# Moving the modulation gate's loads and dot products from the score units to the value stage of a differential-attention layer

### What does this kernel compute?

```python
c_act = silu(c)                                   # (1, 2048)
mod = c_act @ ada_w + ada_b                       # (1, 3*2048): shift, scale, gate
h = rmsnorm(x, norm_g) * (1 + scale) + shift
q, k, v, g = split(h @ w_in)                      # 8 heads, two q/k maps per head
p = softmax(q k^T * dk**-0.5 - slopes * dist)     # causal, two maps
o = rmsnorm((p[0] - lam * p[1]) @ v, subln_g) * (1 - lam_init)
y = (o * silu(g)) @ w_out
x = x + gate * y                                  # the modulation gate, used only here
out = rmsnorm(x, final_g)
```

### What does the change do?

The gate's 16 loads and dots leave units 4 to 11. Each of the 16 value steps gets one dot, as the last VectorE instruction of its step, and one load two steps ahead, as the last of its step in the queue. The first two loads wait until the last attention block is combined, since the tiles now lie in the room of the scores. silu(c), c_row, moves to an address that stays free until then, and the room for raw w_v and w_out tiles is dealt out anew: four slots instead of five in the value stage, six in all as before. The row loads of x, for the key norms, stay in the first units, with the second buffer at another address. ScalarE's squares wait for the last dot, whose tile shares their room; the attention transposes no longer wait for the dots.

```diff
-RAW_SLOTS = 5
+RAW_SLOTS = 4
@@ UNIT_WORK: ("b", 0) and ("b", 1) are taken out @@
-GATE_DOTS = range(4, 12)
@@ buffers, offsets in KB @@
-    xr = [at("x_rows0", 36, [P, D]), at("x_rows1", 198, [P, D])]
+    xr = [at("x_rows0", 36, [P, D]), at("x_rows1", 52, [P, D])]
-    c_row = at("c_row", 52, [P, D])
+    c_row = at("c_row", 198, [P, D])
-    own_T = at("own_T", 198, [P, KT, P])
-    own_sq = at("own_sq", 198, [P, D])
+    own_T = at("own_T", 52, [P, KT, P])
+    own_sq = at("own_sq", 36, [P, D])
-    ada_g = [at("ada_gate0", 36, [P, D]), at("ada_gate1", 198, [P, D])]
+    ada_g = [at(f"ada_gate{i}", 116 + 8 * i, [P, D]) for i in range(2)]
-    wv_raw = [at(f"wv_raw{i}", kb, [P, D]) for i, kb in enumerate((166, 174, 182, 198, 76, 190))]
+    wv_raw = [at(f"wv_raw{i}", kb, [P, D]) for i, kb in enumerate((166, 174, 182, 76, 198, 190))]
@@ SyncE: load_ada_g @@
                 if d < 2:
 
-                    sp.wait_ge(key_ssq_ready, NKT)
-                    sp.wait_ge(rstd_ps, 2)
+                    sp.wait_ge(attn_ready, JB)
                 else:
                     sp.wait_ge(gate_dotted, d - 1)
@@ SyncE: load_wv @@
                 elif i == 3:
 
-                    sp.wait_ge(gate_dotted, KT)
-                elif i == 4:
-
                     sp.wait_ge(g_step, G_STEPS)
                 elif i == WIDEN:
 
+                    sp.wait_ge(gate_dotted, KT)
+                elif i == WIDEN + 1:
+
                     sp.wait_ge(t_lo_ready, KT)
                 else:
-                    sp.wait_ge(wv_lo_ready, i - RAW_SLOTS + (i < WIDEN))
+                    sp.wait_ge(wv_lo_ready, i - RAW_SLOTS + 1 - 2 * (i > WIDEN))
@@ SyncE: the order in the units and the value stage @@
-                if u == GATE_DOTS[0] - 1:
-                    load_ada_g(0)
-                    load_ada_g(1)
...
-                    if kind == "b" and 1 <= n < KT - 1:
-                        load_ada_g(n + 1)
...
             load_wv(3)
-            load_wv(4)
             load_wv(2)
+            load_ada_g(0)
+            load_ada_g(1)
             for d in range(KT):
                 if d + 2 < KT:
                     load_xc(d + 2)
                 load_wv(d + RAW_SLOTS)
+                if d + 2 < KT:
+                    load_ada_g(d + 2)
@@ ScalarE, ahead of the squares of o @@
+            act.wait_ge(gate_dotted, KT)
@@ VectorE, in the units @@
-                    elif kind == "b":
-                        gate_dot(n)
...
-                if u == GATE_DOTS[-1]:
-                    dve.wait_ge(gate_dotted, KT)
-                    nc.vector.tensor_tensor(gate_cols[:], mod_dot[:, 2, :], cols[:, 2, :], ALU.add).then_inc(gate_cols_ready, 1)
@@ VectorE, in the value stage @@
                 if 1 <= d < KT - 1:
                     split_xc_lo(d + 1)
+                if d < KT:
+                    gate_dot(d)
+                if d == KT - 1:
+                    dve.wait_ge(gate_dotted, KT)
+                    nc.vector.tensor_tensor(gate_cols[:], mod_dot[:, 2, :], cols[:, 2, :], ALU.add).then_inc(gate_cols_ready, 1)
@@ TensorE, ahead of the attention transposes @@
-                        pe.wait_ge(gate_dotted, KT)
```

More of the change, by code:

```diff
@@ L50 @@
 JB_ORDER = (7, 0, 6, 1, 5, 2, 4, 3)
-UNIT_WORK = (("s", 0), ("g", 0), ("x", 0), ("q", 0), ("s", 1), ("s", 2), ("d", 0), ("x", 1), ("q", 1), ("b", 0), ("g", 1), ("r", 0), ("s", 3), ("s", 4), ("x", 2),
-             ("q", 2), ("r", 1), ("g", 2), ("s", 5), ("x", 3), ("b", 1), ("s", 6), ("h", 0), ("q", 3), ("g", 3), ("l", 0), ("s", 7))
+UNIT_WORK = (("s", 0), ("g", 0), ("x", 0), ("q", 0), ("s", 1), ("s", 2), ("d", 0), ("x", 1), ("q", 1), ("g", 1), ("r", 0), ("s", 3), ("s", 4), ("x", 2),
+             ("q", 2), ("r", 1), ("g", 2), ("s", 5), ("x", 3), ("s", 6), ("h", 0), ("q", 3), ("g", 3), ("l", 0), ("s", 7))
 X_UNIT = 4
@@ L238, in build_program @@
     xc_loaded = [sem(f"xc_loaded{i}") for i in range(2)]
-    wv_loaded = [sem(f"wv_loaded{i}") for i in range(RAW_SLOTS + 1)]
+    wv_loaded = [sem(f"wv_loaded{i}") for i in range(RAW_SLOTS + 2)]
     xr_loaded = [sem(f"xr_loaded{i}") for i in range(2)]
@@ L306, in raw_slot @@
     def raw_slot(i):
-        slots = [e % RAW_SLOTS for e in range(WIDEN)] + [RAW_SLOTS]
+        slots = [e % RAW_SLOTS for e in range(WIDEN)] + [RAW_SLOTS, RAW_SLOTS + 1]
         while len(slots) <= i:
-            slots.append(slots[len(slots) - RAW_SLOTS - 1])
+            slots.append(slots[len(slots) - RAW_SLOTS - 2])
         return slots[i], slots[:i].count(slots[i])
@@ L327, in in_unit @@
                 yield kind, i
-            elif kind == "b" and u in GATE_DOTS:
-                yield kind, 2 * (u - GATE_DOTS[0]) + i
     with es, nc.Block() as block:
```

### What did one profiled run look like?

How to read it: one execution, slowest core, us unless ns; L and a number is a source line. 1 busy time by engine, 2 the same in 40 slices (tenths; PEclk the granted TensorE clock), 3 DMA queues, 4 the chain that set the end, 5 groups by cost and what they waited for, 6 DMA issues and landing times.

```text
span 744.9 us, 8659 instructions; the slowest of 8 cores (735.3 to 744.9 us)
## 1 busy us (share of the span) xinstructions
PE 619.9 (83%) x3304; PEld 536.3 (72%) x3304; DVE 536.7 (72%) x589; ACT 312.3 (42%) x392; POOL 156.4 (21%) x89
## 2 busy tenths in 40 slices
PE   4354555557997999999999989998899999998994
PEld 2233334336886888879898979987799999986783
DVE  0787777766464679978998996668666666685975
ACT  4432222224653323222333233356575555556762
POOL 0000000000001698851111111014232222351002
PEclk9976666668998999999999999999999999999998
DMA  7999999999785744557777744280354444436592
GB/s 204 344 324 323 343 337 337 337 323 323 236 290 170 240 141 153 182 191 254 254 253 254 253 131 141 78 275 34 121 214 170 172 172 166 170 113 226 179 336 106
DMA packets 35611, 165.17 MB, mean 222 GB/s; under 512 B 4081, under 2 KB 4337, under 8 KB 22001
## 3 DMA queue, kind: packets, MB, share of 16 engines
q1 hardware_dynamic: 35570, 164.62, 65.9%
HBM read 163.55 MB, written 1.05 MB: 221 GB/s over the span
## 4 chain that ended last, share of the span: by engine, by line
PE 50%; DMA 20%; DVE 17%; issue 7%; ACT 5%; POOL 1%; SPq 0%; ACTq 0%; POOLq 0%; DVEq 0%
DMA ada<-ada_T 15%; PE psA L1071 15%; PE psA L1117 13%; PE psB L1212 6%; PE psA L1232 5%; PE psB L1056 4%; DMA x_rows<-x_rows 4%; PE psB L1092 3%; DVE ada L807 3%; DVE hT_lo L730 2%; DVE scores L760 2%; DVE ada_gate L857 2%; DVE q_tilde_lo L717 1%; DVE wg_lo L717 1%; PE psA L1127 1%
## 5 line engine op out<-in xcount | busy, mean ns | idle before, releaser
L1071 PE MATMUL psA<-hT_hi,q_tilde_hi 128*128 128x512 f32 (+5 forms) x384 | 115.5, 355 | 17.4 <-DVE hT_lo L730 10.1
L1071 PE MATMUL psA<-hT_lo,q_tilde_hi 128*128 128x512 f32 (+5 forms) x384 | 111.5, 345 | 0.0
L1071 PE MATMUL psA<-hT_hi,q_tilde_lo 128*128 128x512 f32 (+5 forms) x384 | 111.5, 345 | 0.0
L760 DVE TENSOR_TENSOR scores<-psA,scores 128x1024 f32<-128x1024 f32 (+3 forms) x96 | 71.0, 751 | 30.0 <-PE psA L1071 29.9
L807 DVE SCALAR_TENSOR_TENSOR ada<-ada,c_row 128x2048 f32<-128x2048 f32 x32 | 73.2, 2288 | 23.3 <-DMA ada<-ada_T 23.3
L1142 PE MATMUL psA<-wq_hi,hq_hi 128*128 128x512 f32 x60 | 30.6, 661 | 70.7 <-DVE hq_lo L717 70.7
L1071 PEld LDWEIGHTS psA<-hT_hi,q_tilde_hi 128*128 128x128 f32 x384 | 68.4, 190 | 28.4 <-issue 12.7
L481 ACT ACTIVATE q_tilde_hi<-psB 128x512 fp32r<-128x512 f32 x64 | 38.1, 597 | 106.9 <-PE psB L1056 106.9
L717 DVE TENSOR_TENSOR wv_lo<-wv_raw,wv_hi 128x2048 fp32r<-128x2048 f32 x24 | 64.8, 2698 | 22.2 <-ACT wv_hi L544 22.2
L1071 PEld LDWEIGHTS psA<-hT_lo,q_tilde_hi 128*128 128x128 f32 x384 | 71.4, 191 | 6.7 <-issue 0.2
L1071 PEld LDWEIGHTS psA<-hT_hi,q_tilde_lo 128*128 128x128 f32 x384 | 71.4, 191 | 5.6
(11 more groups left out here) (143 smaller groups left out, 1247.8 us busy)
## 6 DMA issues: line engine op xcount, KB each, us to landing
ada<-ada_T SPq DMA_DIRECT2D x32, 1024.0 KB, 16.0
wv_raw<-w_vo SPq DMA_DIRECT2D x32, 1024.0 KB, 5.4
wk<-w_k SPq DMA_DIRECT2D x32, 512.0 KB, 7.9
wg_raw<-w_g SPq DMA_DIRECT2D x64, 256.0 KB, 5.1
ada_gate<-ada_T SPq DMA_DIRECT2D x16, 1024.0 KB, 6.7
wq_raw<-w_q SPq DMA_DIRECT2D x15, 1024.0 KB, 18.1
xT<-x_T SPq DMA_DIRECT2D x16, 512.0 KB, 8.9
x_rows<-x_rows SPq DMA_DIRECT2D x8, 1024.0 KB, 10.7
```

Source lines behind the costliest of these rows:

```text
L760: nc.vector.tensor_tensor(tile, ps, tile, ALU.add).then_inc(sc_taken, 1)
L1071: last = nc.tensor.matmul(psA[:, to:to + c1 - c0], qt[m][a][:, kk, jb * P:(jb + 1) * P], hT[(2 * g + kk) % 4][b][:, c0:c1], start=(kk == 0 ...
```

### How fast was the old version?

| what | value |
|---|---|
| time, median of 3 runs | 745.68 us (744.91 to 747.72) |
| profiled execution: its own time | 746.71 us |
| its span on the slowest core | 744.9 us (the cores: 735.3 to 744.9) |
| mean granted TensorE clock of the cores | 0.919 to 0.93 |
| busy: PE, DVE, ACT, POOL | 619.9, 536.7, 312.3, 156.4 us |
| score units with gate dots (4 to 11) | about 278 to 442 us |
| value stage (L1117) | 523.5 to 674 us |
| output projection and the end | about 684 to 745 us |

### What was predicted before the run?

TensorE was taken to set the pace, except in the first pair of units with dots, where VectorE was busy for 40.40 of 43.60 us. Sum: 745.7 - 5.5 gain + 2.3 loss = 742.5 us, range 738.5 to 748.

### Faster or slower?

Change in run time: -0.76%.

The changed kernel takes 742.79 us (median), and the ratio to the kernel before is 0.9924 with a 95% interval of [0.9906, 0.9942]: faster by 0.76%, which is 5.7 us of 745.68. The forecast was 742.5 us, a gain of 3.2 us. The ratio is taken between undisturbed executions; the median of the kernel before in the longer comparison, 748.66 us, has disturbed ones in it and is not set against 742.79.

The account below looks back on a forecast made before the run.

Parts of the forecast that it names:

- The dots cost up to 4.65 us in the first pair of units that has them, 4 us credited: Units 4 and 5: VectorE, busy 40.40 of 43.60 us, sheds four dots of 2.28 us; 4 us gain credited.
- 1.5 us credited for the later pairs: Second pair and the pair from 401.05 us, 2.1 us over the floor by a lengthened hT_lo: 1.5 us gain together.
- The steady value stage holds: Value stage: one dot raises VectorE from about 6.1 to 8.4 us in each 9.44 us step, so TensorE's pace should hold.
- The feared loss of 0.5 us a step: Value stage, 16 steps: GpSimd's x_cols scaling, fed later, hits x_cols_lo, VectorE exceeds 9.44 us; 750.5 us; slower had chance 0.15.
- 1 us lost at the value stage's start: First gate loads queue ahead of the third x_cols tile, and the first dot precedes the first tT_lo: 1 us loss.
- 2.3 us for the last tT_lo beside gate_diag: Value stage's end: gate_diag, started after the last dot, delays the last tT_lo from 677.7 to near 680: 2.3 us loss.
- 1 us back where gate_diag had been: Near 656.6 us: gate_diag leaving its old place, where it held up a VectorE subtract, gives 1 us back.

### Why was the prediction right in direction and too small in size?

The forecast was 742.5 us, faster by 3.2 us; measured were 742.79 us and a ratio of 0.9924 [0.9906, 0.9942], 5.7 us. That lies in the class "faster by over 0.5%", which had a chance of 0.40, and not in the one held likelier, "within 0.5%" with 0.45.

Some names first. A gate dot is VectorE's product of one 1 MB tile of ada_T with silu(c). A name in _lo is a low part that VectorE gets by a subtract: hT_lo, wg_lo and q_tilde_lo in the score units, x_cols_lo, wv_lo and tT_lo in the value stage (of a column tile of x, of w_v, and of the weighed x that w_v multiplies). xT (scaled x), gate_n (the mixer's gate times the norm's gains) and gate_diag (the modulation gate spread out) are made by GpSimd, and og is VectorE's gated output, which TensorE transposes.

The main cause of the gain is shown: four gate dots left the pair of units in which GpSimd adds the ALiBi bias to the scores. There, GpSimd's work holds up VectorE's instructions with both inputs in SBUF: wg_lo takes 1.18 us on the mean there for 0.69 alone, hT_lo up to 2.02 for 1.27, a dot up to 2.63 for 2.28. The adds of score tiles, with one input in PSUM, are not held up (0.94 us for 768 columns there and elsewhere). With 9.1 us of dots on top VectorE and not TensorE set the pace. That pair fell from 44.3 to 39.1 us on the mean of the eight cores, -5.3 us, while the whole span fell by 4.7. With the dots moved only two units on, inside the score units, the kernel took 737.1 us, ratio 0.990; with the dots in place and only the bias moved to units 8 and 9, the long pair moved along (39.0 us for units 4 and 5, 43.6 us for 8 and 9); with the loads kept and the dots cut to one column the pair also took 39.1 us. So it was neither the 1 MB loads nor the units as such.

Step by step:

- **The dots cost up to 4.65 us in the first pair of units that has them, 4 us credited: the right term, sized too low.** It gave 5.3 us. On four cores the pair took 43.5 us and fell to 39.1, 4.4 us, close to the cap. On the other four it took 45.1 and fell by 6.0: there the granted clock fell to its lower level right behind TensorE's wait of 1.8 us for a late hT_lo, and in the changed kernel it fell on no core in this pair. The forecast had no term for the clock. In core 5's window of the kernel before that holds the fall, the mean granted clock is 0.61:

```profile
321.60:326.00 4.40, 4.39 (x16) 3.59 (x17) 1.69 (x2) 0.41 (x1) 4.40 (x3) 0.61 0.94 387
```

- **1.5 us credited for the later pairs: this step failed in size.** Units 6 to 11 took 118.8 us before and 118.6 after, 0.3 us less. Three other kernels with the same score units as the changed one (the dots of the value stage cut to one column, its start rearranged, gate_diag held back) took 118.0, 117.7 and 117.7 there, so 0.3 to 1.1 us came back. The lengthened hT_lo of the last pair went (3.40 us on the slowest core before, 1.3 us after), but with the gate's traffic gone xT lands in 6.0 us (median) instead of 8.9, and GpSimd's scaling of it starts 2.6 to 4.4 us after the hT_hi that opens a pair's stretch instead of 5.9 to 9.9 us. There it meets the wg_lo that stands in front of hT_lo. These two lines of the timeline of core 1 of the changed kernel (start, duration) show it:

```profile
412.20 2.85 DVE L712 TENSOR_TENSOR wg_lo<-wg_raw,wg_hi 128x512 fp32r<-128x512 f32 x1
...
412.11 2.40 POOL L956 TENSOR_TENSOR xT<-xT,rstd_row 128x1024 f32<-128x1024 f32 x1 [19.25 <-DMA xT<-x_T]
```

  A wg_lo takes 0.69 us otherwise. In units 6 to 11 TensorE waited 4.7 us for hT_lo on this core, the most of the eight, and 0.7 to 3.2 on the others, where it had been 3.0 on six cores and 0.9 on two; a core's stretch is about 116 us plus this wait, where the clock did not fall. With all the dots inside the score units, but two units later, it waited 0.9 us on every core, and those units took 116.8 us. That the dots sat there was no cost at all. That the earlier landing is what moves the scaling is read from the two traces; no run changed that alone.
- **The steady value stage holds: right.** TensorE's steps stay at 9.44 us (75.6 us for eight) with VectorE busy 23.99 of 30 us. The 8.4 us forecast for one step came out at 7.5 (23.99 / 30 x 9.44). The feared loss of 0.5 us a step, from GpSimd's scaling of x_cols falling on x_cols_lo, did not come: no x_cols_lo takes over 1.23 us. The scaling falls on tT_lo instead, 1.62 us for 1.23 in most steps and up to 2.96, and TensorE did not have to wait for it.
- **1 us lost at the value stage's start: about right.** From TensorE's first product of that stage to its fourth product with w_v it takes 45.8 us for 44.6, +1.2. On every core TensorE waited 0.9 us for a tT_lo behind the first dot and 0.2 us for an x_cols_lo; on seven of the eight the first dot itself took 3.99 us for 2.28, beside GpSimd's scaling of an x_cols tile. With the dots of the value stage cut to one column the same stretch took 44.8 us. The mean hides the clock, which fell ahead of the first product with w_v on all cores before and on five of eight after. Up to that product it took about 17.4 us for 16.3 with a fall; without one, 15.8 us for the 14.8 of runs whose value stage was as before. So the cost alike for alike is 1 us there and 0.6 behind it.
- **2.3 us for the last tT_lo beside gate_diag: right as a wait, 0.4 less on the path.** TensorE's wait grew from 0.7 to 3.0 us on core 1 and to 2.7 on the other seven, and the stretch from TensorE's last product with w_v but one to the first output projection by 1.9 (13.9 to 15.8). The fall of the clock after the wait, told below, was not in the forecast: it made the last product 1.5 us longer on every core, but what follows it up to the projection became 1.6 us shorter, so little of it is left. With gate_diag held until the last tT_lo was done, tT_lo was back at 1.23 us and the wait at 0.7, but the stretch took 16.1 us, since the block fell on the next subtract (4.54 us for 2.28).
- **1 us back where gate_diag had been: 1.4, but on half of the cores for another reason.** The three steps up to the last product with w_v but one fell from 29.8 to 28.3 us. On four cores of the kernel before, gate_diag held up a wv_lo (5.70 us), and the x_cols_lo behind it made TensorE wait 0.7 us. On the other four it was gate_n, GpSimd's instruction before gate_diag, that held up an x_cols_lo (5.63 us), and TensorE waited 1.5 to 2.0 us for that; for the tT_lo that gate_diag held up there it did not wait. On core 5:

```profile
649.98 6.66 POOL L1024 TENSOR_TENSOR gate_n<-gate_n,subln_row 128x2048 f32<-128x2048 f32 x1
...
652.09 5.63 DVE L717 TENSOR_TENSOR x_cols_lo<-x_cols_raw,x_cols_hi 128x1024 fp32r<-128x1024 f32 x1
```

  In the changed kernel gate_n meets a wv_lo or a tT_lo and no x_cols_lo takes more than 1.23 us. The gain stayed when the dots were cut to one column, so it does not hang on their time; which part of the new order moved gate_n's meeting was not tried.
- **The output projection got 0.8 us shorter,** 46.4 for 47.3, which was not forecast. In the kernel before the granted clock fell to 0.50 in it on four of the eight cores, which took 47.7 to 49.6 us; the other four, and all eight of the changed kernel, kept 1.00 and took 46.1 to 46.9. Why the clock fell on those four stays open.

In sum, on the means of the profiled executions, whose spans differ by 4.7 us and so lie inside the interval of the ratio (4.3 to 7.0 us): 5.5 us gained in the score units for 5.5 forecast, and 0.8 us lost from the value stage on for 2.3. The net was too low mainly because the end gave back more than was set against it (1.4 and 0.8 for 1.0). That the gain in the score units is the forecast one is luck: a term too small (4 for 5.3) and a term too large (1.5 for 0.3) made up for each other.

The Trainium skill has the rule behind the main cause in SBUF — State Buffer, sections "SBUF: two separate sides" and "Who interferes with whom": a GpSimd instruction that reads SBUF and a VectorE instruction with both inputs in SBUF want the same read port, whichever starts first keeps it for the whole instruction, and the other is blocked, not slowed in proportion. This case agrees. wg_lo, with both inputs in SBUF, ranges from 677 to 2894 ns in the kernel before, while q_tilde_lo, the same subtract of the same size with one input in PSUM, never leaves 672 to 694 ns; and the last tT_lo ended 1.08 us after gate_diag, a little less than the 1.23 us that it takes alone.

```profile
L717 DVE TENSOR_TENSOR wg_lo<-wg_raw,wg_hi x64: 677/692/2894, 183.7 to 495.5; 128x512 fp32r<-128x512 f32 x64
...
L717 DVE TENSOR_TENSOR q_tilde_lo<-psB,q_tilde_hi x64: 672/691/694, 179.3 to 497.1; 128x512 fp32r<-128x512 f32 x64
```

### What carries over to other kernels?

Ask of added work not only whether its engine has time to spare, but whether it has it in that stretch together with what the neighbour holds up: four 2.28 us dots were free in a pair of units where GpSimd was busy for 4.8 us and cost 4.4 us, or 6.0 where the clock fell too, in one where it was busy for 29.5 us without them and 38.5 with them. When such work has to move, the nearest place without the neighbour is the first to try: two units further on gave 0.990 [0.9877, 0.9922], against 0.9924 [0.9906, 0.9942] for a move to another stage, which pays at its edges and changes when every load lands. The two intervals overlap a little; the stretches of the profiles put the near move 2.5 us ahead (1.7 in units 4 to 11, 0.8 from the value stage on). In an in-order queue a load that waits for late work delays all loads behind it, and a wait mended in one place should be followed to the next. A wait's price is not only its length: where the clock fell behind it, cores of the same kernel took 1.6 us longer for the same pair of units than those where it did not.

### What did the runs show of the hardware?

- After TensorE's wait of 2.98 us for the last tT_lo, which ended at 673.17, the granted clock fell to its lower level, 0.50 of full speed (1.2 GHz of 2.4), at about 673.4 us (0.86 on the mean of 672 to 674), and the 24 products of the last step took 4.63 us for the usual 2.92. Windows of core 1 of the changed kernel:

```profile
670.00:672.00 2.00, 0.20 (x2) 0.00 (x0) 2.00 (x1) 1.71 (x1) 2.00 (x1) 1.00 0.83 262
672.00:674.00 2.00, 0.83 (x5) 0.83 (x6) 2.00 (x2) 2.00 (x2) 0.04 (x1) 0.86 0.81 311
674.00:676.00 2.00, 2.00 (x11) 2.00 (x11) 2.00 (x2) 0.92 (x6) 0.00 (x0) 0.50 0.76 90
676.00:680.00 4.00, 4.00 (x18) 2.78 (x18) 2.73 (x5) 3.38 (x14) 2.86 (x4) 0.89 1.00 340
```

  A wait of 0.7 us at the same place in the kernel before left the clock at 1.00. A longer wait does not always bring the fall: behind the same wait of 1.8 us for hT_lo at the end of units 4 and 5 of the kernel before, the clock fell on cores 2 to 5 and stayed at 1.00 on cores 0, 1, 6 and 7.
- The block works both ways and on the dot too: GpSimd's scaling of an x_cols tile takes 1.90 us alone and up to 3.78 us when VectorE was there first, and a dot of 2.28 us took up to 3.99 us. An add of a score tile, with one input in PSUM, takes 0.94 to 0.96 us for 768 columns with GpSimd at work and without.
